# Attention scores as 64-row matmuls in pairs of key tiles, with the diagonal mask moved into ScalarE's exponential

### What is the reference?

```python
def diff_attention(q, k, v, lam):          # q, k: (B, H, 2, S, 64); v: (B, H, S, 128)
    key_chunk = jnp.arange(S) // 64
    ...
        mask = key_chunk[None, :] <= q_chunk[:, None]
        s = jnp.einsum('bhmqd,bhmkd->bhmqk', qb, k).astype(jnp.float32) * scale
        s = jnp.where(mask, s, -jnp.inf)
        p = jax.nn.softmax(s, axis=-1)
        a = p[:, :, 0] - lam * p[:, :, 1]
        return jnp.einsum('bhqk,bhkd->bhqd', a.astype(v.dtype), v)

def hybrid_layer(x, ...):
    h = rms_norm(x, pre_g)
    z = h @ w_in                           # q, k, v, three gates, pool input, gating inputs
    ...
    o = diff_attention(q, k, v, lam)
    o = rms_norm(o, subln_g) * (1.0 - lam_init)
    y_a = o.transpose(0, 2, 1, 3).reshape(B, S, BRANCH_WIDTH)
    y_b = multi_scale_pool(p_in, pool_w, pool_b, pool_scale)
    y_c = spatial_gating(s_u, s_v, sgu_ln_g, sgu_ln_b, sgu_w, sgu_b)
    ys = jnp.stack([y_a, y_b, y_c], axis=2) * jax.nn.silu(jnp.stack([g_a, g_b, g_c], axis=2))
    branch = jnp.einsum('bsnw,nwd->bsnd', ys, w_branch)
    merged = jnp.sum(gates * branch, axis=2)
    return x + rms_norm(merged @ w_out, post_g)
```

### What does the change do?

Queries and keys lie in one array without zero rows; the scores of map 0 use rows 0 to 63 and those of map 1 rows 64 to 127, for both items of a pair before the weighted sums of the pair before. The mask matmuls, their arrays and their loads are gone; on diagonal tiles the first 64 columns are exponentiated by an instruction of their own, with a bias of -30000 on keys 64 to 127. Background projections come in halves of four matmuls; transposes stand where no projection is half done. GpSimd does the last multiplication of the normalised output, in place of VectorE, and VectorE's combination is in pieces of 128.

```diff
+def plan_fills():
+    fills = [[] for _ in range(PAIRS)]
+    halves = [(h, u, half) for h, u in LATER_QK for half in range(2)]
+    due = [i if i < 8 else 8 + ((i - 8) * 60) // 47 for i in range(len(halves))]
+    ends = [g // 2 for g, (h, qb, kt, r) in enumerate(ITEMS) if r == 3]
+    blocks = [(e + 3, n) for n, e in enumerate(ends[:-1])]
+    for p in range(PAIRS):
+        while halves and due[0] <= p:
+            h, u, half = halves.pop(0)
+            due.pop(0)
+            fills[p].append(("QK", h, u, half))
+            is_open = half == 0
+        if blocks and blocks[0][0] <= p and not is_open:
+            n = blocks.pop(0)[1]
+            fills[p].append(("TE", n // 4, n % 4, 0))
...
-        def scores(g):
-            h, qb, kt, r = ITEMS[g]
...
-            for m in range(2):
-                ins = pe.matmul(out=PS[:, b0 + m, c0:512], lhsT=M.QK[:, h % 2, 2, kt * 128:(kt + 1) * 128],
-                                rhs=M.QK[:, h % 2, m, qb * 512 + c0:(qb + 1) * 512],
-                                start=True, stop=(r < 0), skip_group_check=True)
-                if r >= 0:
-                    ins = pe.matmul(out=PS[:, b0 + m, c0:c0 + 64], lhsT=M.MA[:], rhs=M.MB[:],
-                                    start=False, stop=True, skip_group_check=True)
-            filled(ins, ("S", l, g))
+        def scores(p):
+            for i in range(2):
+                g = 2 * p + i
+                h, qb, kt, r = ITEMS[g]
+                c0 = 128 * max(r, 0)
+                b0 = 2 * i
...
+                for m in range(2):
+                    rows = slice(64 * m, 64 * m + 64)
+                    ins = pe.matmul(out=PS[:, b0 + m, c0:512], lhsT=M.QK[rows, h % 2, 1, kt * 128:(kt + 1) * 128],
+                                    rhs=M.QK[rows, h % 2, 0, qb * 512 + c0:(qb + 1) * 512],
+                                    start=True, stop=True, skip_group_check=True)
+                filled(ins, ("S", l, g))
...
         scores(0)
-        scores(1)
-        for g in range(len(ITEMS)):
-            if g + 2 < len(ITEMS):
-                scores(g + 2)
-            weighted(g)
-            for kind, h, n in BACKGROUND[g]:
+        for p in range(PAIRS):
+            if p + 1 < PAIRS:
+                scores(p + 1)
+            weighted(p)
+            for kind, h, u, half in FILLS[p]:
                 if kind == "QK":
-                    qk_unit(h, n, 7)
+                    for k in range(4 * half, 4 * half + 4):
+                        qk_matmul(h, u, k, 7)
                 else:
-                    te_unit(h, n)
+                    te_unit(h, u)
...
-            drain(act.activation(out=M.PTB[:, g % 3, :, c0:512], in_=PS[:, b - 1:b + 1, c0:512], func=AF.Exp,
+            if r >= 0:
+                act.activation(out=M.PTB[:, g % 4, :, c0:c0 + 64], in_=PS[:, b - 1:b + 1, c0:c0 + 64], func=AF.Exp,
+                               scale=0.125, bias=M.VPP[:, L * NPP:L * NPP + 1])
+                c0 += 64
+            drain(act.activation(out=M.PTB[:, g % 4, :, c0:512], in_=PS[:, b - 1:b + 1, c0:512], func=AF.Exp,
                                  scale=0.125), b)
...
-        dve.memset(M.QK[64:128, :, 0, :], 0.0).then_inc(S.zero, 1)
-        dve.memset(M.QK[0:64, :, 1, :], 0.0).then_inc(S.zero, 1)
...
-            if u >= 4:
-                drain(dve.tensor_copy(out=M.QK[:, h % 2, 2, cs], in_=PS[:, b, :]), b)
-            else:
-                dve.tensor_copy(out=M.QK[0:64, h % 2, 0, cs], in_=PS[0:64, b, :])
-                drain(dve.tensor_copy(out=M.QK[64:128, h % 2, 1, cs], in_=PS[64:128, b, :]), b)
+            drain(dve.tensor_copy(out=M.QK[:, h % 2, u // 4, cs], in_=PS[:, b, :]), b)
...
+            for j in range(4):
+                step(dve.tensor_scalar(out=M.T1[:, j, :], in0=M.OS[:, j, 1, 0:128], scalar1=M.RS[:, j, 1:2],
+                                       scalar2=ST[:, 8:9], op0=ALU.mult, op1=ALU.mult))
             stepped()
+            for j in range(4):
+                step(dve.scalar_tensor_tensor(out=M.OUN[:, n % 2, j, :], in0=M.OS[:, j, 0, 0:128],
+                                              scalar=M.RS[:, j, 0:1], in1=M.T1[:, j, :], op0=ALU.mult, op1=ALU.add))
             stepped()
+            for j in range(4):
+                dve.scalar_tensor_tensor(out=M.T1[:, j, :], in0=M.OUN[:, n % 2, j, :], scalar=1.0, in1=M.OUN[:, n % 2, j, :],
+                                         op0=ALU.mult, op1=ALU.mult, accum_out=M.OSS[:, n % 2, j:j + 1]).then_inc(S.oss, 1)
...
+            pool.tensor_tensor(out=M.ONB[:, n % 2, :, :], in0=M.OUN[:, n % 2, :, :],
+                               in1=M.OR[:, 1, :].unsqueeze(2).to_broadcast([128, 4, 128]), op=ALU.mult).then_inc(S.onb, 1)
```

More of the change, by code:

```diff
@@ L41 @@
 POOL_UNITS = [(g, hp) for g in (3, 2, 1, 0) for hp in range(2)]
+PAIRS = len(ITEMS) // 2
 FIRST_QK = [(0, 0), (0, 4), (0, 1), (0, 5)]
 LATER_QK = [(h, u) for h in range(4) for u in (0, 4, 1, 5, 2, 6, 3, 7) if (h, u) not in FIRST_QK]
[L49 to L54, removed]
+def plan_fills():
[13 more added lines that the diff above has]
+            fills[p].append(("TE", n // 4, n % 4, 0))
+    assert not halves and not blocks
+    return fills
+FILLS = plan_fills()
 def o_place(j, m):
@@ L93, in build @@
     M.sgu_w_d = din("sgu_wT", [L, 128, 4, 128])
-    M.vec_pp_d = din("vec_pp", [128, L * NPP])
+    M.vec_pp_d = din("vec_pp", [128, L * NPP + 1])
     M.pre_g_d = din("pre_g_rep", [128, L, 1024])
@@ L102, in build @@
     M.rcnt_d = din("rcnt", [128, 4, 16])
-    M.mask_a_d = din("mask_a", [128, 128])
-    M.mask_b_d = din("mask_b", [128, 64])
     M.y_d = nc.dram_tensor("y", [T, D], F32, kind="ExternalOutput").ap()
@@ L113, in build @@
     M.IDENT = sb("IDENT", [128, 128], BF16)
-    M.VPP = sb("VPP", [128, L * NPP], F32)
+    M.VPP = sb("VPP", [128, L * NPP + 1], F32)
     M.PW = sb("PW", [128, 4, 128], BF16)
@@ L120, in build @@
     M.JL = sb("JL", [128, 2, 64], F32)
-    M.MA = sb("MA", [128, 128], BF16)
-    M.MB = sb("MB", [128, 64], BF16)
     M.NHALF = sb("NHALF", [128, 16], F32)
     M.OR = sb("OR", [128, 2, 4], F32)
-    M.OSS = sb("OSS", [128, 4], F32)
+    M.OSS = sb("OSS", [128, 2, 4], F32)
     M.RS = sb("RS", [128, 4, 2], F32)
@@ L131, in build @@
     with tmp("LAMV", [128, 4, 64], F32) as M.LAMV, tmp("VA", [128, NT, 4, 130], BF16) as M.VA, \
[L132 to L135, removed]
+            tmp("OUN", [128, 2, 4, 128], F32) as M.OUN, tmp("T1", [128, 4, 128], F32) as M.T1, \
+            tmp("OS", [128, 4, 2, 130], F32) as M.OS:
+        with tmp("PTB", [128, 4, 2, 512], BF16) as M.PTB, tmp("QK", [128, 2, 2, T], BF16) as M.QK, \
+                tmp("PAD", [128, 1536], BF16), tmp("ONB", [128, 2, 4, 128], BF16) as M.ONB:
             pass
@@ L156, in build @@
     S = Mem()
-    S.vpp, S.rcnt, S.ident, S.mask = sem("vpp_in"), sem("rcnt_in"), sem("ident_in"), sem("mask_in")
+    S.vpp, S.rcnt, S.ident = sem("vpp_in"), sem("rcnt_in"), sem("ident_in")
     S.x = [sem(f"x_in{g}") for g in range(4)]
@@ L169, in build @@
     S.ssq, S.vn, S.pss, S.psq = sem("sgu_roots"), sem("sgu_scaled"), sem("out_squares"), sem("out_roots")
-    S.const, S.lam, S.zero, S.rstd, S.xs = sem("consts_done"), sem("lam_done"), sem("zeros_done"), sem("rstd_done"), sem("xs_done")
+    S.const, S.lam, S.ones, S.rstd, S.xs = sem("consts_done"), sem("lam_done"), sem("ones_set"), sem("rstd_done"), sem("xs_done")
     S.dve, S.oss, S.onb, S.pl = sem("dve_step"), sem("o_squares"), sem("onb_done"), sem("pooled")
@@ L236, in pe_program @@
     pe.wait_ge(S.ident, 16)
-    pe.wait_ge(S.mask, 32)
     for l in range(L):
@@ L319, in weighted @@
[L319 to L323, removed]
-                for m in range(2):
[L325 to L332, removed]
+        def scores(p):
[4 more added lines that the diff above has]
+                b0 = 2 * i
+                wait_drained(("QK", l, h, 4 + kt // 4))
+                wait_drained(("QK", l, h, qb))
+                if p == 0:
+                    pe.wait_ge(S.drained[b0], B.n[b0])
+                open_bank(("S", l, g), b0 + 1)
+                for m in range(2):
+                    rows = slice(64 * m, 64 * m + 64)
[3 more added lines that the diff above has]
+                filled(ins, ("S", l, g))
@@ new lines, in weighted @@
+        def weighted(p):
+            for g in (2 * p, 2 * p + 1):
+                h, qb, kt, r = ITEMS[g]
+                wait_drained(("S", l, g))
+                for j in range(max(r, 0), 4):
+                    for m in range(2):
+                        b, c = o_place(j, m)
+                        first = kt == 0 and c == 0
+                        if first:
+                            open_bank(("O", l, h, qb, b), b)
+                        ins = pe.matmul(out=PS[:, b, c:c + 130], lhsT=M.PTB[:, g % 4, m, j * 128:(j + 1) * 128],
+                                        rhs=M.VA[:, kt, h, 0:130], start=first, stop=(r == j), skip_group_check=True)
+                        if (r, j, m) in ((1, 1, 0), (2, 2, 1), (3, 3, 1)):
```

(70 more changed lines are left out.)

### What did one profiled run look like?

One profiled execution on the slowest core, in us unless ns is written; L12 is line 12 of the kernel. 1 busy time (PEld: TensorE's weight loads), 2 busy tenths in 40 slices (PEclk: granted clock), 3 DMA queues, 4 the chain that ended last, 5 costly groups with the idle time before them and its releaser, 6 DMA issues.

```text
span 1647.9 us, 25747 instructions; the slowest of 8 cores (1633.8 to 1647.9 us)
## 1 busy us (share of the span) xinstructions
PE 1454.3 (88%) x8736; PEld 739.9 (45%) x8736; DVE 781.8 (47%) x1202; ACT 715.7 (43%) x1072; POOL 378.1 (23%) x362
## 2 busy tenths in 40 slices
PE   1899888899897999999828988888998889999997
PEld 1345555544343444444314455555443434444443
DVE  4415655775374224422644166656853732253226
ACT  5336566655352223322362365566454522232223
POOL 0001001124042333333300011001230513333333
PEclk9899999999998999999958999999999989999999
DMA  9421011103312453544230210011031134356442
GB/s 249 58 26 14 1 27 27 27 1 44 56 30 40 76 79 59 87 87 62 45 61 13 27 14 13 16 26 27 1 71 29 30 58 73 69 123 130 77 81 103
DMA packets 43566, 88.05 MB, mean 53 GB/s; under 512 B 2480, under 2 KB 33968, under 8 KB 39344
## 3 DMA queue, kind: packets, MB, share of 16 engines
q0 software_dynamic: 36816, 65.62, 25.0%
q1 hardware_dynamic: 6336, 20.12, 3.5%
q10 hardware_dynamic: 288, 0.66, 0.2%
HBM read 143.62 MB, written 8.39 MB: 92 GB/s over the span
## 4 chain that ended last, share of the span: by engine, by line
PE 68%; DVE 14%; issue 9%; DMA 4%; ACT 3%; POOL 1%; DVEq 1%; SPq 1%; ACTq 0%; POOLq 0%
PE PS L434 19%; PE PS L222 13%; PE PS L444 9%; PE PS L229 7%; PE PS L278 6%; PE PS L329 5%; PE PS L311 5%; DVE OT L870 2%; DMA X<-x 1%; DMA RING<-w_c 1%; DVE XS L678 1%; DVE OS L708 1%; ACT PTB L517 1%; PE PS L458 1%; PE PS L252 1%
## 5 line engine op out<-in xcount | busy, mean ns | idle before, releaser
L434 PE MATMUL PS<-HT,RING 128*128 128x512 bf16 x1536 | 348.5, 384 | 7.8 <-DVE YC L835 4.3
L517 ACT ACTIVATE PTB<-PS 128x1024 bf16<-128x1024 f32 (+1 forms) x320 | 271.6, 894 | 156.4 <-PE PS L311 94.1
L852 DVE TENSOR_TENSOR M<-PS,GT 128x512 f32<-128x512 f32 x192 | 132.5, 691 | 371.7 <-PE PS L444 274.8
L222 PE MATMUL PS<-HT,RING 128*128 128x512 bf16 x1280 | 287.7, 383 | 4.5 <-DVE YA L701 4.2
L600 ACT ACTIVATE GT<-PS,VPP 128x512 bf16<-128x512 f32 x192 | 131.5, 687 | 349.7 <-PE PS L434 349.7
L434 PEld LDWEIGHTS PS<-HT,RING 128*128 128x128 bf16 x1536 | 151.6, 99 | 194.4 <-issue 18.0
L222 PEld LDWEIGHTS PS<-HT,RING 128*128 128x128 bf16 x1280 | 124.9, 99 | 152.6 <-issue 10.9
L329 PE MATMUL PS<-VA,PTB 128*128 128x130 bf16 x2176 | 179.6, 221 | 10.7 <-DVE OS L708 9.8
L311 PE MATMUL PS<-QK 128*128 128x512 bf16 (+3 forms) x640 | 174.4, 349 | 15.6 <-ACT PTB L517 15.4
L329 PEld LDWEIGHTS PS<-VA,PTB 128*128 128x128 bf16 x2176 | 141.8, 98 | 67.2 <-issue 17.5
L970 POOL TENSOR_TENSOR M<-M 128x512 f32<-128x512 f32 x64 | 80.7, 1260 | 283.4 <-DVE M L852 283.4
(11 more groups left out here) (109 smaller groups left out, 1637.9 us busy)
## 6 DMA issues: line engine op xcount, KB each, us to landing
RING<-w_c POOLq DMA_DIRECT2D x32, 1152.0 KB, 9.9
RING<-w_in_p POOLq DMA_DIRECT2D x14, 1024.0 KB, 11.0
X<-x SPq DMA_DIRECT2D x16, 512.0 KB, 13.9
RING<-w_out_p POOLq DMA_DIRECT2D x8, 1024.0 KB, 9.8
y<-X SPq DMA_DIRECT2D x16, 512.0 KB, 2.7
RING<-w_in_p POOLq DMA_DIRECT2D x8, 512.0 KB, 5.7
GREP<-post_g_rep SPq DMA_DIRECT2D x2, 512.0 KB, 4.1
GREP<-pre_g_rep ACTq DMA_DIRECT2D x1, 512.0 KB, 5.5
```

What stands on the lines that cost most here:

```text
L222: ins = pe.matmul(out=PS[:, b, :], lhsT=W[:, k, col0:col0 + 128], rhs=HT[:, k, tb * 512:(tb + 1) * 512], start=(k == 0), stop=(k == 7))
L434: ins = pe.matmul(out=PS[:, b, :], lhsT=W[:, (n * 8 + k) * 128:(n * 8 + k + 1) * 128], rhs=HT[:, k, tb * 512:(tb + 1) * 512], start=(k == ...
L517: drain(act.activation(out=M.PTB[:, g % 3, :, c0:512], in_=PS[:, b - 1:b + 1, c0:512], func=AF.Exp, scale=0.125), b)
L852: drain(dve.tensor_tensor(out=(M.M0, M.M1, M.M1)[n][:], in0=PS[:, b, :], in1=M.GT[:, n, :], op=ALU.mult), b)
```

### What were the times without the change?

| what | value |
|---|---|
| time, median of 3 | 1648.08 us |
| span of the profiled core (that execution's own time) | 1647.9 us; all cores 1633.8 to 1647.9 us |
| busy, share of the span | TensorE 88%, VectorE 47%, ScalarE 43%, GpSimd 23% |
| mean granted TensorE clock, cores | 0.960 to 0.965 |
| attention stage, layer 0 (120 to 340 us) | TensorE busy 192.9 of 220 us, VectorE 130.9, ScalarE 137.1, granted clock 0.98 |
| exponentials (L517) | 320, ScalarE busy 271.6 us; 1024 elements about 1.02 us, 256 elements about 0.38 us |

### What was predicted before the run?

The prediction took TensorE's time per pair of key tiles to bound attention. In us, 1648 - 62 (overlap) - 15 (masks) + 44 (changes of shape) + 12 (transposes' waits) = 1627, range 1592 to 1662.

### What happened to the run time?

New time over old: 1.0211, so slower.

The changed kernel takes 1684.09 us (median of 4) against 1647.76 us before: a ratio of 1.0211, 95% interval 1.0195 to 1.0228. It is slower by 36 us. The profiled execution spans 1682.5 us, and the mean granted TensorE clock of the cores is 0.947 to 0.954, where it was 0.960 to 0.965.

The account below looks back on a forecast made before the run.

Parts of the forecast that it names:

- TensorE sets the pace, so its time per pair of tiles decides: Attention stage: TensorE, busy 192.9 of 220 us in layer 0 against ScalarE's 137.1, was taken to set the time.
- The overlap of the two 64-row maps takes 62 us off: Scores on TensorE: the two maps run side by side, so 139,264 columns at 0.44 ns vanish, 62 us less.
- 320 changes of shape cost 44 us: TensorE in attention: switching between 64-row and 128-row work twice a pair, estimated at 138 ns each, adds 44 us.
- The masks cost 15 us: Scores on TensorE: 256 mask matmuls go, each delaying the next start by about 60 ns, 15 us less together.
- Transposes behind a projection half add 12 us; the rest of VectorE's chain is covered by lookahead: Finished blocks' transposes: about 24 waits for VectorE's copy in the same bank add some 12 us; VectorE's longer chain adds nothing.
- ScalarE's extra exponentials stay below TensorE's time: ScalarE in attention: its 128 extra exponentials stay below TensorE's time; no term in the sum.
- The strongest way to the other side was no overlap, or changes at twice the price: Scores on TensorE: without overlap 1689 us, with shape changes at twice the estimate 1671 us; slower by over 0.2%: chance 0.18.

### Why was the prediction wrong?

The forecast was 1627 us, 21 us faster; the kernel took 1684 us, 36 us slower. **The main cause is TensorE waiting for VectorE's copies of projections out of the one bank that projections and transposes share, because the copies stood in VectorE's order behind the combination of a finished block: such waits grew from 14.0 us to 72.2 us.** With the copy put ahead of the combination, and nothing else, the ratio to the kernel before fell from 1.0211 to 0.9982 (0.9921 to 1.0042) and attention from 473.8 to 428.1 us. In executions whose eight cores had the same granted clock within 0.01, that kernel took 1638.9 to 1640.5 us, the changed kernel 1682.1 to 1684.6 us and the kernel before 1646.1 to 1649.1 us: the whole loss is gone, and some 8 us are gained.

- *TensorE sets the pace, so its time per pair of tiles decides.* Half right. In the changed kernel it was idle for 104.9 of 473.8 us of attention (54.3 of 433.0 before), and the order of another engine's work decided.
- *The overlap of the two 64-row maps takes 62 us off.* The mechanism is shown: four 512-column scores pass in 0.54 us from first start to the next group's start, a change of shape included, where full-row ones take 0.86 us.
- *320 changes of shape cost 44 us.* It was an estimate of 0.138 us each. Read off the timelines of the changed kernel and of one with all 128 rows in the scores it is about 0.10 us each, by estimate 32 us in all. The Trainium skill, "TensorEngine Tiling (Array Packing)", Key Properties, says that tiles run in parallel and that a change of tiling mode drains the engine. The trace agrees with the first (two 64-row scores of 512 columns take 0.39 us together, one full-row score 0.38), and the 0.10 us fit the second.
- *The masks cost 15 us.* It was counted as 60 ns for each of 256, but that is the time from the start of a 128-column score to the mask behind it. The next start follows the mask's by 0.02 to 0.03 us, so by estimate the masks cost about 7 us. They are gone; no run put them back alone.
- *Transposes behind a projection half add 12 us; the rest of VectorE's chain is covered by lookahead.* **This is the step that failed.** The price per wait was read where nothing stood in VectorE's queue: 6.7 us for 7, 0.96 us each (by this price 24 waits are 23 us in all, 10 us more than the 13.3 us of the kernel before, so the 12 was rough too). In the changed kernel 28 such waits took 54.8 us, 1.96 us each, the longest 4.50 us, and projections waited another 17.4 us. The lookahead over pairs feeds ScalarE, but nothing runs ahead in a bank with one copy outstanding. The Trainium skill, "TensorEngine Tiling (Array Packing)", PSUM Bottleneck, says that tiling speeds up TensorE but not the copying out of PSUM. The trace agrees as far as this: scores fell from 174.4 to 102.2 us of busy time, and a projection's copy took 0.69 us still. But VectorE had time to spare, busy for 207.1 of 473.8 us of attention (257.6 of 433.0 before): its order was the loss, not its speed.
- *Missing from the sum: the clock.* In the changed kernel's attention TensorE was busy for 368.9 us, at a granted clock of 0.94 and 0.91. With the copies first it was busy for 350.5 us for the same matmuls, at 0.97. So some 18 us of the loss lie in a lower granted clock. Right behind the wait of 4.50 us the clock was 0.50, and four scores took 1.04 us, not 0.61. Without packing the same holds: 0.94 with the waits, 0.98 with copies first and early transposes.
- *ScalarE's extra exponentials stay below TensorE's time.* They do in the sum (busy for 287.2 of 473.8 us of attention), but TensorE's waits for exponentials rose from 15.4 to 29.1 us, and to 31.2 us with copies first.
- *The strongest way to the other side was no overlap, or changes at twice the price.* The time, 1684 us, lies near those of that sentence (1671 and 1689 us), but neither happened: with all 128 rows in the scores the kernel took 1709.97 us, not less.

With copies first and transposes moved to where no projection is half done, the kernel took 1649.17 us, a ratio of 1.0005 (0.9965 to 1.0045): the move of the transposes gives the 8 us of gain away again. TensorE's waits add up to 78.2 us there and to 77.7 us with copies first alone, but they are others: GpSimd's product takes 18.6 us of them where it took 4.7. The same kernel without packing took 1654.21 us, so packing is worth about 5 us there; in the changed kernel it is worth about 11 us, by one execution (1695.2 against 1682.1 to 1684.6 us). Left open, since not tried: what the split exponentials, the pair order of scores and the move of the product to GpSimd each cost.

### What carries over to other kernels?

When work of one engine is laid out anew, lay out the order of the engine that empties its buffers too: with one buffer between them, the price of a wait is not the copy but all that the copying engine has ahead of it. Put short copies that release a buffer ahead of long chains that release nothing. And price a wait from the place where it will stand, not from its mean in the kernel before; a long one also slows the matmuls behind it. Try edits both alone and together: the move of the transposes gave some 18 us by itself and cost some 9 us on top of the new order of copies.

### What did the runs show of the hardware?

- Two 64-row matmuls in the upper and lower rows of TensorE, into different banks, ran fully side by side: 0.61 us for four of 512 columns, against 1.03 us for four full-row ones (to the modelled end of the last).
- A change between 64-row and 128-row matmuls cost about 0.10 us each way.
- The granted clock went with the waits, for the same matmuls: with packing 0.94 and 0.91 in the two attention stages, 0.97 once the copies came first; without packing 0.94 and 0.94, and 0.98 with copies first and early transposes. Behind a wait of 4.50 us it was 0.50, the lower of its two levels.
- VectorE's copy of 64 partitions x 512 out of PSUM (0.67 to 0.69 us in the kernel before) took as long as that of 128 partitions x 512 (0.69 us), so one copy for two halves its time.
